# S5 layer of a two-layer decoder step: the last sums and differences of the prompt's states on GpSimd

### What is the reference?

```python
def s5_mixer(u, h0, a_re, a_im, log_dt, b_re, b_im, c_re, c_im, d_skip, w_glu):
    dt = jnp.exp(log_dt)[:, None]
    decay = jnp.exp(dt * a_re)
    ab_re, ab_im = decay * jnp.cos(dt * a_im), decay * jnp.sin(dt * a_im)
    ...
    bu_re = jnp.einsum("btgc,gnc->tbgn", ug, bb_re)
    bu_im = jnp.einsum("btgc,gnc->tbgn", ug, bb_im)
    ...
    _, _, x_re, x_im = lax.associative_scan(_complex_affine_combine, (a_seq_re, a_seq_im, bu_re, bu_im), axis=0)
    y = einsum("tbgn,gcn->btgc", x_re, c_re) - einsum("tbgn,gcn->btgc", x_im, c_im)
    y = y.reshape(bsz, t, d) + d_skip * u
    z = jax.nn.gelu(y) @ w_glu
    return z[..., :d] * jax.nn.sigmoid(z[..., d:]), new_state
```

### What does the change do?

GpSimd does the subtraction and the addition of `states_out` for each part, in its stream of load issues: the first half's four parts ahead of the issue of adaLN load 6, the second half's ahead of that of load 10. VectorE only scans and turns back, and signals each part with a new semaphore; before the turn back of parts 2 and 3 it waits, as it did, until the part two before has been written. Three semaphores elsewhere in the kernel are merged into others, which makes room for the new one; the order of work there stays.

```diff
+            def states_out(half, e):
+                p1, p2 = t12[:, e % 2, 0], t12[:, e % 2, 1]
+                x = X[:, 16 * half:16 * half + 16].rearrange("p (k e) r t -> p k e r t", e=4)[:, :, e, :, 1:STEPS + 1]
+                tiles = lambda ap: ap.rearrange("p (k t) -> p k t", k=4)
+                pool.wait_ge(N.turned_back, 4 * half + e + 1)
+                nc.gpsimd.tensor_tensor(x[:, :, 0], tiles(p1[:, 0:TP]), tiles(p2[:, TP:2 * TP]), ALU.subtract)
+                nc.gpsimd.tensor_tensor(x[:, :, 1], tiles(p2[:, 0:TP]), tiles(p1[:, TP:2 * TP]), ALU.add).then_inc(N.x_done, 1)
+
             load_mlp(0)
             for i in range(12):
                 n = PANEL["ada3"] + i
                 if i == 6:
                     pool.wait_ge(N.u_mm, 8)
+                if i in (6, 10):
+                    for e in range(4):
+                        states_out(i // 10, e)
                 pool.wait_ge(N.mm_done, mlp_done(n - SLOTS + 1))
                 pool.dma_start(panels[:, n % SLOTS, :].rearrange("p (k c) -> p k c", k=KC),
...
                 if e >= 2:
                     dve.wait_ge(N.x_done, 4 * half + e - 1)
                 dve.wait_ge(N.dve_step, scanned)
                 tt(halves(p1), z, table(cosT, half, e), ALU.mult)
-                return mark(tt(halves(p2), z, table(sinT, half, e), ALU.mult))
-
-            def states_out(half, e, turned):
-                p1, p2 = t12[:, e % 2, 0], t12[:, e % 2, 1]
-                x = X[:, 16 * half:16 * half + 16].rearrange("p (k e) r t -> p k e r t", e=4)[:, :, e, :, 1:STEPS + 1]
-                tiles = lambda ap: ap.rearrange("p (k t) -> p k t", k=4)
-                dve.wait_ge(N.dve_step, turned)
-                tt(x[:, :, 0], tiles(p1[:, 0:TP]), tiles(p2[:, TP:2 * TP]), ALU.subtract)
-                tt(x[:, :, 1], tiles(p2[:, 0:TP]), tiles(p1[:, TP:2 * TP]), ALU.add).then_inc(N.x_done, 1)
+                tt(halves(p2), z, table(sinT, half, e), ALU.mult).then_inc(N.turned_back, 1)

             def states(half):

                 scanned = scan(half, 0)
-                turned = None
-                for e in range(5):
+                for e in range(4):
                     ahead = scan(half, e + 1) if e < 3 else None
-                    now = turn_back(half, e, scanned) if e < 4 else None
-                    if e:
-                        states_out(half, e - 1, turned)
-                    scanned, turned = ahead, now
+                    turn_back(half, e, scanned)
+                    scanned = ahead
```

More of the change, by code:

```diff
@@ L145, in __init__ @@
         self.cmp2_mm = sem("cmp2_mm")
-        self.kc_ss = sem("kc_ss")
-        self.kc_std = sem("kc_std")
         self.kdup_ready = sem("kdup_ready")
@@ L220, in __init__ @@
         self.bias_nsa = sem("bias_nsa")
-        self.qs_normed = sem("qs_normed")
         self.keys_tr = sem("keys_tr")
@@ L230, in __init__ @@
         self.padded_ready = sem("padded_ready")
+        self.turned_back = sem("turned_back")
 def program(nc, I, O):
@@ L851, in _ @@
                 if p == 1:
-                    pe.wait_ge(N.qs_normed, 1)
+                    pe.wait_ge(N.zs_normed, 1)
                     spread_q(MQ, bank[6:8])
@@ L1083, in score_keys @@
                 last.then_inc(N.keys_mm, 1)
-            pe.wait_ge(N.zs_normed, 1)
+            pe.wait_ge(N.zs_normed, 2)
             for h in range(NSA_H):
@@ L1675, in _ @@
             pair_steps(0, 4)
-            act.wait_ge(N.zs_normed, 1)
+            act.wait_ge(N.zs_normed, 2)
             act.wait_ge(N.moba_scored, 1)
@@ L1700, in _ @@
             evac_keys(0, 2)
-            act.wait_ge(N.kc_ss, 1)
+            act.wait_ge(N.head_sums, 5)
             f(ssc[:, 0:4], ssc[:, 0:4], ACT.Sqrt)
-            f(ssc[0:8, 4:6], ssc[0:8, 4:6], ACT.Sqrt).then_inc(N.kc_std, 1)
+            f(ssc[0:8, 4:6], ssc[0:8, 4:6], ACT.Sqrt).then_inc(N.head_roots, 1)
             evac_keys(2, 8)
@@ L1707, in _ @@
             evac_keys(8, 15)
-            act.wait_ge(N.head_sums, 5)
+            act.wait_ge(N.head_sums, 6)
             f(at(ss[:, 16:], (28, 2), (1, 12)), at(ss[:, 16:], (28, 2), (1, 12)), ACT.Sqrt).then_inc(N.head_roots, 1)
@@ L2010, in _ @@
             then(tt(v, v, at(sss, (1, 8), (0, 64)), ALU.mult))
-            tt(v, v, at(qkg[0:8, 0, :], (0, 8), (1, 64)), ALU.mult).then_inc(N.qs_normed, 1)
+            tt(v, v, at(qkg[0:8, 0, :], (0, 8), (1, 64)), ALU.mult).then_inc(N.zs_normed, 1)
             dve.wait_ge(N.z_ev, 5)
@@ L2094, in _ @@
             scaled(zs_heads, sss, GROUPS_S, GAINS[2:], 1).then_inc(N.zs_normed, 1)
-            dve.wait_ge(N.zs_normed, 1)
+            dve.wait_ge(N.zs_normed, 2)
             for i, c0 in enumerate((KSEL, KWIN)):
@@ L2179, in _ @@
             ts(ssc[:, 0:4], ssc[:, 0:4], 1.0 / HD, EPS, ALU.mult, ALU.add)
-            ts(ssc[0:8, 4:6], ssc[0:8, 4:6], 1.0 / HD, EPS, ALU.mult, ALU.add).then_inc(N.kc_ss, 1)
-            dve.wait_ge(N.kc_std, 1)
+            ts(ssc[0:8, 4:6], ssc[0:8, 4:6], 1.0 / HD, EPS, ALU.mult, ALU.add).then_inc(N.head_sums, 1)
+            dve.wait_ge(N.head_roots, 5)
             rcp(ssc[:, 0:4], ssc[:, 0:4])
@@ L2224, in _ @@
             dve.wait_ge(N.osum_ready, 2)
-            head_norms(zf, ss, GROUPS[1:], sqf, 2, 5)
+            head_norms(zf, ss, GROUPS[1:], sqf, 2, 6)
             then(scaled(z_heads, ss, GROUPS[1:], GAINS[2:], 2))
```

### What did one profiled run look like?

The page is one execution under the profiler, slowest core; times in us unless marked ns, Lnnn a source line. Parts: engine busy times, 40 slices in busy tenths (PEclk is TensorE's granted clock), DMA queues, the critical chain, the costliest instruction groups (busy, mean ns, idle before and its releaser), DMA issues.

```text
span 1168.0 us, 20152 instructions
## 1 busy us (share of the span) xinstructions
PE 1012.3 (87%) x7924; PEld 741.9 (64%) x7924; DVE 422.8 (36%) x902; ACT 256.7 (22%) x546; POOL 137.6 (12%) x180
## 2 busy tenths in 40 slices
PE   4868999965788867897999999986799799999998
PEld 2546533332144645576888888865578588878886
DVE  0434028877332638114994200038811300000000
ACT  3244021111033426213123341022111211100001
POOL 2000000011024210000111011111121011111110
PEclk9779989985797758798999999997789899999999
DMA  9983547998977492308644444453464345444440
GB/s 316 345 284 111 206 144 270 384 321 311 383 257 231 139 343 84 89 1 203 201 133 140 144 145 135 136 192 119 136 191 119 107 138 147 147 144 141 147 144 37
DMA packets 105576, 215.06 MB, mean 184 GB/s; under 512 B 20560, under 2 KB 53136, under 8 KB 105401
## 3 DMA queue, kind: packets, MB, share of 16 engines
q0 software_dynamic: 40160, 153.20, 39.1%
q1 hardware_dynamic: 63434, 57.81, 15.6%
q10 hardware_dynamic: 1904, 2.94, 0.7%
HBM read 210.63 MB, written 7.48 MB: 187 GB/s over the span
## 4 chain that ended last, share of the span: by engine, by line
PE 66%; DMA 11%; DVE 8%; SPq 7%; issue 4%; ACT 2%; DVEq 0%; ACTq 0%; POOL 0%; POOLq 0%
PE psum L1250 20%; PE psum L1241 18%; DMA sb_arena<-in_cache_moba_kv 6%; PE psum L1464 5%; PE psum L660 3%; SPq L389 3%; PE psum L1225 3%; PE psum L808 3%; SPq L440 2%; PE psum L844 2%; DVE sb_sq L2030 2%; DVE sb_sq L2034 2%; DMA sb_ring<-in_mlp_w 2%; DMA sb_arena<-in_attn_qk_g 2%; PE psum L941 1%
## 5 line engine op out<-in xcount | busy, mean ns | idle before, releaser
L1241 PE MATMUL psum<-sb_hT,sb_ring 128*128 128x264 f32 x1024 | 233.2, 391 | 13.5 <-ACT sb_hT L1513 6.8
L1250 PE MATMUL psum<-sb_arena,sb_ring 128*128 128x264 f32 x1024 | 229.1, 386 | 2.6 <-DVE sb_arena L2280 2.4
L1241 PEld LDWEIGHTS psum<-sb_hT,sb_ring 128*128 128x128 f32 x1024 | 196.9, 193 | 48.0 <-issue 6.8
L1250 PEld LDWEIGHTS psum<-sb_arena,sb_ring 128*128 128x128 f32 x1024 | 194.2, 190 | 36.3 <-issue 3.2
L660 PE MATMUL psum<-sb_cst,sb_arena 128*128 128x128 f32 (+3 forms) x451 | 78.5, 314 | 34.1 <-DVE sb_arena L2063 9.5
L660 PEld LDWEIGHTS psum<-sb_cst,sb_arena 128*128 128x128 f32 (+3 forms) x451 | 56.2, 158 | 51.6 <-issue 23.4
L2287 DVE SCALAR_TENSOR_TENSOR sb_xT<-psum,sb_mods,sb_xT 128x256 f32<-128x256 f32 (+1 forms) x16 | 7.7, 484 | 222.9 <-PE psum L1250 222.9
L844 PE MATMUL psum<-sb_ring,sb_hT 128*128 128x512 f32 (+1 forms) x192 | 79.4, 567 | 0.0
L2280 DVE TENSOR_TENSOR sb_arena<-sb_arena x16 | 19.7, 1257 | 127.2 <-ACT sb_arena L1751 108.3
L844 PEld LDWEIGHTS psum<-sb_ring,sb_hT 128*128 128x128 f32 x192 | 35.5, 190 | 44.2 <-issue 39.8
L596 POOL DMA_DIRECT2D sb_ring<-in_mlp_w x28 | 24.8, 885 | 313.4 <-issue 149.5
(11 more groups left out here) (434 smaller groups left out, 1095.5 us busy)
## 6 DMA issues: line engine op xcount, KB each, us to landing
sb_ring<-in_mlp_w POOLq DMA_DIRECT2D x64, 1024.0 KB, 6.0
sb_arena<-in_cache_moba_kv SPq DMA_DIRECT2D x108, 256.0 KB, 6.7
sb_ring<-in_attn_ada_w POOLq DMA_DIRECT2D x6, 2048.0 KB, 22.0
sb_ring<-in_mlp_ada_w POOLq DMA_DIRECT2D x6, 2048.0 KB, 11.7
sb_ring<-in_ssm_ada_w POOLq DMA_DIRECT2D x6, 2048.0 KB, 17.4
sb_ring<-in_mlp_ada_w POOLq DMA_DIRECT2D x12, 1024.0 KB, 6.9
sb_ring<-in_attn_w_in POOLq DMA_DIRECT2D x5, 2048.0 KB, 11.3
sb_arena<-in_cache_nsa_kv SPq DMA_DIRECT2D x64, 128.0 KB, 2.8
```

What stands on the lines that cost most here:

```text
L1241: last = mm(bank[m % 4][:, 0:T], panels[:, j, 256 * k + P * ch:256 * k + P * ch + P], hT[:, k, :], start=(k == 0), stop=(k == KC - 1))
L1250: last = mm(bank[2 * pair + c][:, 0:T], panels[:, j, 256 * f + P * c:256 * f + P * c + P], actT[:, 8 * j + f, :], start=(j == 0 and f == 0 ...
```

### How long did it take before?

| what | us |
|---|---|
| median of 3 runs (1169.03 to 1173.6) | 1171.63 |
| profiled execution, its own time | 1169.77 |
| its span in the profile | 1168.0 |
| TensorE busy | 1012.3 |
| VectorE busy | 422.8 |
| GpSimd busy | 137.6 |

### What was expected?

VectorE's chain was taken to bound the first half; in the second, TensorE's own earlier work left 1.46 us of slack. Sum: 1171.6 - 0.8 (gain) + 2 (late loads), about 1173 us, range 1168.5 to 1179.5.

### Did it help?

Run time went up by 0.63%.

The changed kernel took 1177.94 us (median of 8 runs, 1173.06 to 1185.59) beside 1170.72 us before (8 runs, 1169.03 to 1176.12): a ratio of 1.0063, 95% interval 1.0033 to 1.0094, so slower by about 7 us.

The account below looks back on a forecast made before the run.

Parts of the forecast that it names:

- the likeliest case: Whole kernel: no change that counts, about 1173 us; chance 0.75, against 0.05 for faster and 0.2 for slower.
- the charge for the late loads: First half's outputs: four adaLN loads, issued near 815 instead of 806.53, lengthen TensorE's pause; 2 us charged.
- The gain in the first half: First half's end: without four VectorE sums the last turn back ends 1.33 us earlier; gain 0.2 to 1.4 us, about 0.8.
- The rival that the two engines take turns: Sums: VectorE and GpSimd alternate, first half ends 2.5 us late; with 3 us of pauses 1178 us; chance 0.25.
- The chip's rule behind that rival: SBUF ports: a VectorE operation with two SBUF inputs and a GpSimd one reading SBUF exclude each other; no row showed it.

### Why was the prediction right on the place and wrong on the sizes?

The prediction named no change that counts, 1173 us, with a range up to 1179.5. The range holds the measured 1177.94, but the likeliest case does not: the kernel is slower by 0.63% (0.33% to 0.94%), in a second set of runs by 0.39% (0.10% to 0.67%). All profiled executions are laid side by side here, in us. A scan is the first half's first one; the outputs are TensorE's multiplications by the output matrices, in two groups, one for each half of the states; a pause is time in which TensorE waits for nothing that the profile shows; the stage runs from VectorE's first product to the first GLU matmul.

```
kernel                                scan to  pauses, 1st  of these in  1st to 2nd  2nd outputs  whole   time over
                                      outputs  to 2nd outp. 1st outputs  outputs     to GLU       stage   before
before                                12.5     5.9          2.4          24.8        16.5         61.8
changed                               14.1     8.9          6.0          28.0        17.7         68.3    1.0063
changed, run again                    14.2     7.1          3.8          27.6        19.8         69.5    1.0039
sums on VectorE, loads 6 to 9 held    12.5     7.5          4.7          26.2        19.0         65.7    1.0054
same, load 10 held as well            12.5     8.1          4.7          26.8        19.5         67.3    1.0054
sums on GpSimd, loads 6 to 9 first    15.0     3.3          0.0          25.0        18.8         67.4    1.0014
changed, loads 6 to 9 of 8 columns    14.1     4.1          0.6          25.0        18.8         65.9    1.0030
second half's sums on GpSimd          12.5     7.8          3.2          25.3        19.6         65.3    1.0015
```

**The main cause is the loads, not the sums.** GpSimd both issues the weights of the last adaLN and does the sums, so four loads of 1 MB moved behind the first half's last sum, from 9 us ahead of TensorE's outputs to their very start. With nothing but that moved and every sum left on VectorE, the kernel took 1174.99 us against 1170.08, a ratio of 1.0054 (1.0029 to 1.0078), about the whole loss. That run is made from the kernel before, so neither the sums nor the merged semaphores are in it. With the sums on GpSimd and the loads ahead of them it took 1173.84 against 1173.12, 1.0014 (0.9986 to 1.0041), not distinguishable from no loss. In the traces the lateness shows where the loads' data ran, in TensorE's first group of outputs: its pauses there are 3.8 to 6.0 us in the four traces with the loads late, 2.4 and 3.2 us in the two with the loads 9 us ahead, none with the loads 11.6 us ahead, and 0.6 us when the late loads carried almost no data. From the first to the second outputs it takes 26.2 to 28.0 us with the loads late, and 24.8 to 25.3 us in the four other traces.

**The step that was mis-sized is the charge for the late loads.** The prediction said that the loads would run under the first half's outputs and lengthen TensorE's pauses there, and charged 2 us. Place and kind were right, and the pauses themselves grew by about that: 1.4 to 3.6 us over the 2.4 us of the kernel before. But holding these loads alone cost 4.9 us by the medians and 6.3 us by the ratio (0.0054 x 1170): late loads cost more than the pause that was charged. The trace of that run places 1.4 us of it between the two groups of outputs. It is 2.5 us longer behind the second group too, but so are traces of kernels without a clear loss (2.4 and 3.1 us), so that part cannot be put down to the loads; where the rest lies stays open. The charge was taken from a 3.52 us pause in the second half's outputs, said to come right after such loads; the row quoted shows no load. The trace has two adaLN loads at 836.32 and 838.03 and four GLU loads of 512 KB issued from 839.74 on, ahead of that pause from 844.50 to 848.02.

**The gain in the first half was a loss.** It was to be 0.2 to 1.4 us, from a GpSimd pair of 1.3 to 2.5 us that runs beside VectorE. A pair took 2.0 to 2.2 us while VectorE worked and 1.4 us at the end, within the estimate, but VectorE does not run beside it: behind each of the first two hand-overs a scan and a product stretch from about 0.68 to 1.15 us, and behind the third one product, five operations in the half. In place of ending 1.3 us earlier, the last turn back ends 1.0 us later (12.0 us after the first scan, before 11.0). GpSimd's last pair then starts another 0.5 us behind that, at 811.87, because its third pair ends only then. The outputs start 1.6 us later (14.1 against 12.5), the same to 0.1 us in all three traces with GpSimd in this order.

**The rival that the two engines take turns (chance 0.25) was right in kind; that its 1178 us meets the measured 1177.94 is luck.** It put the half's delay at 2.5 us, which measured 1.6, added 1.0 us for the second half, which measured nothing, and took 3 us of pauses, while most of the loss comes from holding the loads. In the second half the turns cost nothing in the changed kernel, since TensorE's longer pauses hid them: the states of that half are done 3.0 us before TensorE gets to them. In the two kernels with shorter pauses TensorE waits 1.8 and 1.9 us for that half's sums. What the turns cost in time was not measured by itself: no run has the sums on GpSimd with the loads just as before.

**The chip's rule behind that rival held.** The Trainium skill, SBUF — State Buffer, section "Who interferes with whom", says that a VectorE instruction with two SBUF inputs contends with a GpSimd instruction that reads SBUF, and calls the shared ports an exclusive lock. The trace agrees, down to single operations (the last section).

**What stays open.** From the second half's outputs to the GLU the trace of before took 16.5 us and the seven others 17.7 to 19.8, also where the loads of that half went out as before (19.0). There is one trace of the kernel before, so whether its 16.5 us is typical was not shown. Single traces also differ ahead of the stage, in work that is the same: it begins between 790.8 and 798.8 us. So the stage of one trace does not add up to a loss in the medians (67.4 us with a ratio of 1.0014, 65.7 us with 1.0054). The pauses are not the whole of a stretch either: the second trace of the changed kernel has 1.8 us less of them between the outputs than the first, and is only 0.4 us shorter there, at a mean granted TensorE clock of 0.66 of full speed against 0.70. Over the whole run the clock explains little: it averaged 0.902 in the 12 runs with loads 6 to 9 held and 0.904 in the 29 of the kernel before, and in these runs 0.01 less went with about 5 us more, which makes, as an estimate, 1 us of the 4.9. That the pauses are TensorE waiting for its instructions is inferred: an instruction packet moves around the 3.6 us pause, and the pauses in the outputs shrink when the data goes away; no row names what ended them.

### What carries over to other kernels?

An engine that also issues loads should not be given arithmetic without asking what its queue holds behind it: here four loads held back cost 4.9 us, where moving the sums was to gain 0.8 us. Before taking an operation off VectorE, see whether its other operations read two tiles of SBUF at that time; if GpSimd's work does so too, count both in one line, not side by side. In this kernel a stretch of some 640 matmuls in 25 us took longer with 4 MB of transfers issued at its start, so try bulk loads first under a stretch in which TensorE waits for another engine.

### What did the runs show of the hardware that was not expected?

GpSimd's and VectorE's operations alternate one by one. In the second half of the changed kernel (start, duration, engine):

```profile
831.31 1.75 DVE L2505 TENSOR_TENSOR_SCAN sb_arena<-sb_arena 128x256 f32<-128x256 f32 x2
831.47 1.05 POOL L609 TENSOR_TENSOR sb_arena<-sb_arena 128x256 f32<-128x256 f32 x1 [1.23 <-DVE sb_arena L2516]
...
832.48 1.11 POOL L610 TENSOR_TENSOR sb_arena<-sb_arena 128x256 f32<-128x256 f32 x1
832.99 1.15 DVE L2515 TENSOR_TENSOR sb_arena<-sb_arena 128x512 f32<-128x512 f32 x1
```

The ends are GpSimd's first sum 832.52, the second scan 831.31 + 1.75 = 833.06, GpSimd's second sum 833.59, VectorE's product 834.14: 0.54, 0.53 and 0.55 us apart, a little less than an operation takes alone (0.59 us from scan to scan, 0.68 us from sum to sum). So each engine's operation seems to work only when the other's has ended, and its record includes the wait. A sum that took VectorE 0.33 us so lengthens one of VectorE's other operations by about 0.48 us in five of eight cases: what the engine gave away came back, 4.8 of 5.3 us. GpSimd's subtraction of 256 columns with VectorE idle took 0.72 us at 811.87, against VectorE's 0.42. By the Trainium skill, GPSIMD Engine Reference, section 3.1, 2048 columns take GpSimd 4497 ns, which makes an estimate of 0.56 us for 256; the measured 0.72 us is above it.
